# Entry of an eight-core diffusion layer: one more shift unit summed on VectorE, chunk 2's mean taken without folding, two squares moved up

## The edit

Four edits, all in the entry:

1. Unit 2 moves from `FIRST_PE` to `FIRST_VECTOR`. VectorE does `first_unit(2)` right behind `first_unit(5)`, ahead of `first_coefs(1)`. TensorE's 16 matmuls for it become 2, and `first_up(0, 2)` now stands ahead of them. In the place where unit 2 was, 8 warm-ups stand.
2. Chunk 2 is no longer in `FOLDED`: `fold(2)` is dropped on VectorE and `mean(2)` has 8 blocks instead of 2.
3. ScalarE does `square(2)` and `square(3)` both right behind blocks (0, 2) and (0, 3), ahead of blocks (0, 4) and (0, 5). Before, `square(3)` stood behind these.
4. On TensorE, `first_sums(7)` moves from behind `first_up(1, 1)` to ahead of it.

```diff
-    FOLDED = (2, 3)
+    FOLDED = (3,)
...
-    FIRST_VECTOR, FIRST_PE = (4, 5, 6, 7), (0, 1, 2, 3)
+    FIRST_VECTOR, FIRST_PE = (2, 4, 5, 6, 7), (0, 1, 3)
...
-                                warm(1, 5 if u == 2 else 6)
+                                warm(1)
...
             first_sums(1)
             first_sums(5)
+            warm(8, 5)
+            first_up(0, 2)
             first_sums(2)
-            first_up(0, 2)
             first_sums(6)
             first_up(0, 3)
             pre.mean(pe, 2)
...
             first_up(1, 0)
+            first_sums(7)
             first_up(1, 1)
-            first_sums(7)
             first_up(1, 2)
...
                 highs((0, 2 * s), (0, 2 * s + 1))
-                if s:
-                    square(s + 1)
+                if s == 1:
+                    square(2)
+                    square(3)
             pre.root(act, 2)
             pre.root(act, 3)
...
             first_unit(5)
+            first_unit(2)
             first_coefs(1)
             lows((0, 2), (0, 3))
             first_unit(6)
             first_coefs(2)
-            pre.fold(dve, 2)
             lows((0, 4), (0, 5))
             pre.fold(dve, 3)
```

## The computation

```python
def rmsnorm(x, g):
    y = xf * lax.rsqrt(jnp.mean(xf * xf, axis=-1, keepdims=True) + EPS)
    return (y * g.astype(jnp.float32)).astype(x.dtype)
def ada_modulation(cond, w_ada, b_ada):
    m = jax.nn.silu(cond) @ w_ada + b_ada
    return m.reshape(cond.shape[0], N_MOD, D_MODEL)
def modulated(x, i):
    return rmsnorm(x, w['norm_pre'][i]) * (1 + mod[:, 3 * i + 1, None]) + mod[:, 3 * i, None]
x = residual(x, swiglu(modulated(x, 0), w['ffn_w1'][0], w['ffn_w3'][0], w['ffn_w2'][0]), 0, 0.5)
```

## Where the time went without the edit

| | |
|---|---|
| time, median of 3 runs | 1225.17 us (1224.84 to 1226.66) |
| time of the profiled execution | 1222.73 us |
| its span, slowest core (core 0) | 1220.9 us |
| spans of the eight cores | 1211.3 to 1220.9 us |
| TensorE busy | 1169.1 us, 96% of the span |
| VectorE busy | 720.9 us, 59% |
| ScalarE busy | 380.7 us, 31% |
| 16 DMA engines | 110 GB/s read from memory over the span |

### One profiled run, no edit

The page is one execution under the profiler, slowest core; times in us unless marked ns, Lnnn a source line. Parts: engine busy times, 40 slices in busy tenths (PEclk is TensorE's granted clock), DMA queues, the critical chain, the costliest instruction groups (busy, mean ns, idle before and its releaser), DMA issues. The chain is left out here.

```text
span 1220.9 us, 15178 instructions; the slowest of 8 cores (1211.3 to 1220.9 us)
## 1 busy us (share of the span) xinstructions
PE 1169.1 (96%) x6132; PEld 1009.7 (83%) x6132; DVE 720.9 (59%) x1237; ACT 380.7 (31%) x614; POOL 132.8 (11%) x88
## 2 busy tenths in 40 slices
PE   7999999999999999999999999989999899799996
PEld 7878888888888888888888878789987678699995
DVE  3576546464738375554646452788166765767871
ACT  4232211212111111111211111555262256766761
POOL 0000101010101001010101000433134220000000
PEclk8799999999999999999999999999988899899998
DMA  8902323141323314141323103111360032467850
GB/s 281 337 8 87 123 80 125 69 138 69 129 79 99 109 60 147 35 138 61 124 75 121 35 1 116 62 72 38 110 201 2 2 118 76 169 205 251 279 193 24
DMA packets 31705, 135.80 MB, mean 111 GB/s; under 512 B 4241, under 2 KB 6463, under 8 KB 25747
## 3 DMA queue, kind: packets, MB, share of 16 engines
q1 hardware_dynamic: 31635, 134.84, 32.8%
HBM read 133.68 MB, written 1.14 MB: 110 GB/s over the span
## 5 line engine op out<-in xcount | busy, mean ns | idle before, releaser
L217 PE MATMUL banks<-h_hi,f_hi 128*128 128x512 f32 x704 | 278.1, 395 | 4.7 <-DVE h_lo L400 3.3
L218 PE MATMUL banks<-h_lo,f_hi 128*128 128x512 f32 x704 | 275.9, 392 | 0.0
L219 PE MATMUL banks<-h_hi,f_lo 128*128 128x512 f32 x704 | 275.6, 392 | 0.0
L217 PEld LDWEIGHTS banks<-h_hi,f_hi 128*128 128x128 f32 x704 | 133.4, 190 | 35.5 <-DVE h_lo L400 5.2
L219 PEld LDWEIGHTS banks<-h_hi,f_lo 128*128 128x128 f32 x704 | 133.5, 190 | 28.1
L218 PEld LDWEIGHTS banks<-h_lo,f_hi 128*128 128x128 f32 x704 | 133.6, 190 | 27.3
L1518 DVE TENSOR_TENSOR f_act<-banks,f_act 128x512 f32<-128x512 f32 x44 | 30.4, 692 | 207.4 <-ACT f_act L1211 207.4
L217 PE MATMUL banks<-f_hid_hi,f_hi 128*128 128x512 f32 x352 | 137.5, 391 | 2.7 <-DVE acc L1531 2.2
L1531 DVE TENSOR_TENSOR acc<-banks,acc 128x512 f32<-128x512 f32 x160 | 108.3, 688 | 52.2 <-PE banks L219 52.2
L218 PE MATMUL banks<-f_hid_lo,f_hi 128*128 128x512 f32 x352 | 137.0, 389 | 0.0
L219 PE MATMUL banks<-f_hid_hi,f_lo 128*128 128x512 f32 x352 | 137.0, 389 | 0.0
(11 more groups left out here) (283 smaller groups left out, 1818.8 us busy)
## 6 DMA issues: line engine op xcount, KB each, us to landing
f_raw<-ffn SPq DMA_DIRECT2D x66, 512.0 KB, 4.1
ada<-w_ada SPq DMA_DIRECT2D x28, 1024.0 KB, 5.2
last_raw<-ffn SPq DMA_DIRECT2D x44, 512.0 KB, 5.2
last_raw<-ffn_down SPq DMA_DIRECT2D x16, 704.0 KB, 6.4
ada_first<-w_ada SPq DMA_DIRECT2D x8, 1024.0 KB, 24.8
pw_raw<-w_pw SPq DMA_DIRECT2D x12, 512.0 KB, 4.6
acc<-x SPq DMA_DIRECT2D x4, 1024.0 KB, 20.0
x<-x SPq DMA_DIRECT2D x4, 1024.0 KB, 12.4
```

The source lines that it names most:

```text
L217: pe.matmul(out, w_hi, x_hi, start=first, stop=False, **kw)
L218: pe.matmul(out, w_hi, x_lo, start=False, stop=False, **kw)
L219: return pe.matmul(out, w_lo, x_hi, start=False, stop=last, **kw)
```

## Expected

TensorE, busy for 96% of the span, was taken to bound the kernel, so time gained in the entry is kept. The terms sum to -4.4 us, from 1225.17 to 1220.8 us; the range is 1217.3 to 1223.6 us.

## Timing with the edit

Run time stayed within half a per cent, down by 0.41%.

| | before | after |
|---|---|---|
| time, median | 1226.66 us (5 runs) | 1220.98 us (5 runs) |
| ratio | | 0.9959, 95% interval 0.9941 to 0.9976 |
| profiled execution, its slowest core's span | 1222.73, 1220.9 us | 1221.59, 1219.8 us |
| mean span of the eight cores, profiled execution | 1216.9 us | 1213.3 us |
| first SiLU of ScalarE, mean of the eight cores | 83.6 us | 77.9 us |

The kernel became 0.41% faster, about 5.0 us (2.9 to 7.2), where 4.4 were forecast; the median is 0.2 us from the one on record.

What follows compares the result with a forecast made beforehand.

Steps and rivals of the forecast that it cites:

- Items 1 and 2: Unit 2 leaves TensorE, 7.68 us less; on VectorE it takes 3.44 us of idle time, leaving 1.8 us.
- Rival D: Unit 2 is late on VectorE, at worst 3.3 us; time then 1222.4 us; chance 0.04.
- Item 3: Eight warm-ups on TensorE ahead of block (0, 2): 4.56 us taken, with bounds of 2.9 and 4.56.
- Item 4: Block (0, 2) on TensorE runs mostly at 2.4 GHz behind the warm-ups: a gain of 1.7 us.
- rival B: Warm-ups don't bring the clock back, it rises only in block (0, 2): -2.7 us, 1222.5 us; chance 0.14.
- Item 5: Short sums of unit 2 on TensorE: 0.36 us more; no wait for VectorE's unit 6.
- Item 6: Mean of chunk 2 unfolded on TensorE: twelve records more, costing 2.69 us.
- Items 7 and 8: TensorE's waits ahead of block (0, 4), 1.02 us, and ahead of mean 3, 0.81 us, go.
- Item 9: Unit 3 keeps one slow clock stretch; earlier unit 7 sums remove the wait ahead of block (0, 6): -0.78 us.
- Rival C: The clock is not lost at all in the entry: -6.1 us, or 1219.1 us; chance 0.13.
- Rival E: Clock stays at 1.2 GHz up to unit 3: +7.6 us, 1232.8 us; chance 0.05 together with a strong Rival F.
- Rival F: Entry gain given back later by slow clock stretches in the last third: 1223 to 1225 us; chance 0.08.

Runs made afterwards that it cites:

- e1: The changed kernel without its eight warm-ups ahead of block (0, 2); median 1222.2 us, ratio to the kernel before 0.9972.
- e4: The kernel before with only unit 2's move to VectorE, eight warm-ups and block (0, 2) ahead of its short sums; median 1220.7 us, ratio 0.9988.
- e3: The changed kernel with chunk 2's mean folded again; median 1221.3 us, ratio to the kernel before 0.9988.
- e2: The changed kernel with unit 2 back on TensorE, the other three edits kept; median 1228.7 us, ratio to the kernel before 1.0014.

## Afterwards

### Why the forecast held, and where it was off

**What bounds the entry, and that its gain is passed on.** It held. Among e1 to e4 the mean span of the cores moves with the marker: from e3 to e2 the marker by 5.8 us, the mean span by 5.6. Against before, the markers moved by -3.1, +0.5, -5.3 and -4.1 us (e1 to e4), the mean spans by -3.2, +0.6, -5.0 and -4.9, or -4.1 and -3.4 for e3 and e4 with the two executions of 1237 us. This agreement is rougher than its digits: before's marker comes from its profiled execution, whose mean span was 3.0 us below that of the nine.

**Items 1 and 2, unit 2.** Right. VectorE took it in 3.44 us, as forecast, inside its idle time; 2.5 us were left on core 4, and 1.0 on core 0, for which 1.8 was forecast. Rival D did not happen: VectorE began unit 2 without a wait on all eight cores.

**Item 3, the warm-ups.** Mis-sized: 3.41 us on core 4 and 3.3 in the mean of the eight cores (2.9 to 3.4), instead of 4.56. On core 3, the one with 2.9, TensorE then waited 0.19 us for the data of block (0, 2), so the lower bound was right. They did run at 1.2 GHz on core 4, but 3.41 / 8 is 0.43 each, and not 0.57. The 0.57 that I took from the earlier trace rows was the distance from a warm-up to the two-column matmul behind it; in a row of warm-ups they follow more closely. The row for 18 of them, which I used as the other bound, was the nearer one, and it held the price at each clock: in the trace its records stand 0.21 us apart up to 9.4 us and 0.11 behind, two to a warm-up, so eight at 1.2 GHz could have been read there as 3.4 us.

**Item 4, the clock of block (0, 2).** The size was right: the block took 4.90 us before and 3.28 after in the mean, 1.6 less, with 1.7 forecast. Over the eight cores the clock came back from 0.05 us (core 0) to 2.7 us (core 2) behind the start of the block, 1.0 in the mean, where it had been 3.2 to 5.8 before, 4.5 in the mean. Within half a microsecond, as I had written for core 0, it was there on three cores. So rival B is refuted for most cores and half true for one, and e1, where it is 4.3 us again, shows that the warm-ups are the cause. The argument was weaker than its result: 4.56 us of warm-ups should have outlasted the 4.0 us of blocks that it took before, and they lasted 3.3. From the first warm-up to the full clock it was 4.3 us in the mean, about as long as from the first matmul of the block before. The warm-ups moved most of that time out of the block.

**Item 5.** "No wait, with 1.0 us to spare" missed: units 2 and 6 took 49.87 - 48.85 = 1.02 us on core 4 instead of 0.72. VectorE's unit 6 ended at about the moment at which TensorE came, since the warm-ups were shorter, and on cores 0, 5 and 6 TensorE waited 0.19 to 0.22 us for it. It was one of my signs of being wrong; it cost 0.2 us in the mean.

**Item 6.** 3.26 us for the long mean, 3.58 assumed.

**Items 7 and 8.** The waits went, as written. Items 6 and 7 said that the unfolding costs 2.69 - 1.02 = 1.67 us net; it was 1.40. Item 8 gave 0.81 to the early square; it was 0.88. So the fold of chunk 2 was worth more than its wait, by my own sum already.

**Item 9.** The wait ahead of (0, 6) is gone, and 0.9 us with it, where 0.78 was forecast. The second slow stretch stayed, 3.4 us on seven cores and none on core 2.

**The sum.** Up to unit 3 it was -3.6, and the mean over the cores is 20.91 - 25.33 = -4.42. By parts, forecast and measured: unit 5 to block (0, 2) -3.12 and -3.92, block (0, 2) -1.70 and -1.61, the short sums +0.36 and +0.59, the rest +0.86 and +0.53. The term that was mis-sized is the warm-ups, put 1.2 us too dear; against it, unit 2 itself took about 0.4 us less in the mean than on core 0, so that less was saved. At the marker it was -4.4 forecast and -5.7 measured. That the median came within 0.2 us of the one on record is therefore in part luck.

**Rival C, a clock that is not lost.** It did not come: the granted clock went down on every core ahead of or within the warm-ups, also on those where it was still full at 41.5 us. The gain was near C's 6.1 us at the marker, but by another way, cheaper warm-ups, the full clock soon behind them, and 0.9 us behind unit 3. **Rival E** did not happen. **Rival F** can't be ruled out for one execution: core 4 needed 1140.7 us from its marker to the end, 5.4 us more than before, and that is why the two profiled times are only 1.1 us apart. In the mean of the cores the rest was 1135.4 us, against 1133.3 before. But it is no effect of the change as far as these runs show: e2, without the gain, had 1135.9. In the six profiled executions this rest is 1130.1 to 1142.6 us, for 48 cores of six kernels that do the same work there. It goes with the time at 1.2 GHz behind 90 us, 44 to 74 us (correlation 0.91, 0.36 us for each). The Trainium skill's page TensorE: Matmul & The Clock Gate, Part 1, says that the same kernel sees its clock change at other points in another run. These rows agree as far as they go: they differ from core to core at the same work, but each kernel was profiled once. Before's nine executions of the table have a mean span of 1219.9 us, where the profiled one had 1216.9.

### What to carry to other kernels

Many matmuls of two columns on TensorE cost here their own time (7.7 us for unit 2) and also the clock of the block behind them (1.6 us). Look for an engine that idles in the same stretch, and put a few dense warm-ups where the short matmuls were if the data behind them isn't there yet. Of a change in several parts, measure each by a distance between two marks on TensorE, over all cores: the whole time here could not have told 1.4 us. And compare stretches where the clock was the same: up to unit 3 the totals make the early square and the unfolding look worth nothing together, and the parts show 0.9 us saved and 1.4 us lost. By these parts chunk 2 had better stayed folded, though no time measured here shows it.

### What was not expected of the hardware

Behind eight warm-ups in a row the granted clock came back from 0.50 to 1.00 at 44.0 to 46.7 us on the eight cores, on core 0 with the last warm-up; ahead of them TensorE had done only matmuls of two columns for 3.9 to 5.4 us. In a row a warm-up takes 0.43 us at 1.2 GHz, between short sums 0.57. And the second slow stretch, behind the sums of unit 3, was absent on 1, 2, 2 and 4 of the eight cores (after, e1, e3, e4) and 3.4 us long on others. In e1, e3 and e4 it was 6.8 on others still, within one execution of one program.
